# Attention units with all small products behind the gate product, and a third and fourth transposition bank taken from the score banks

## The edit

The gate product of a unit now runs without a break (but for the compressed branch in four units and the scores of unit 1 in unit 0). Behind it come in one stretch all transpositions of the unit, the scores of unit u + 2 and the values of unit u. The third and fourth transposition of an NSA unit no longer wait for the copies of the first two out of banks 4 and 5; they are written into score banks 0 and 2, once the exponentials of unit u + 1 are done. The scores of NSA units are made in the order of banks 1, 3, 0, 2, and those of banks 0 and 2 wait for the copies of the transpositions that lie there. ScalarE makes all four exponentials of unit u + 1, then the gate's tanh, then its copies, then the rounding of the weights. VectorE makes both halves of `factors` before its copies, and `maxima` before `outputs`.

```diff
 def turn_bank(u, i):
-    return 7 if (u, i) == (0, 1) else 4 + i % 2
+    return 7 if (u, i) == (0, 1) else (4, 5, 0, 2)[i]
...
             def scores(l, u):
-                for m in ((0, 1, 2, 3) if kind == "diff" else (0, 2, 1, 3)):
+                for m in ((0, 1, 2, 3) if kind == "diff" else (1, 3, 0, 2)):
+                    if u >= 2 and HEADS_OF[u - 2] == 4 and m in (0, 2):
+                        copied(copy_at(l, u - 2, 2 + m // 2))
...
             def turn(l, u, i):
-                elif copy_before(l, u, i) is not None:
+                elif i < 2 and copy_before(l, u, i) is not None:
                     copied(copy_before(l, u, i))
+                elif i >= 2 and u + 1 < NU:
+                    pe.wait_ge(at_exp, 2 * (l * NU + u + 2))
...
                 for u in range(NU):
-                    if 0 < u < NU - 1:
-                        scores(l, u + 1)
                     if U_CS <= u < U_SEL:
                         turn_cs(u, u - U_CS)
                     if u > 0:
                         pe.wait_ge(sg, l * NGATE + u)
-                    if UNITS[u][0] == "diff":
-                        between = {KT - 2: lambda: (turn(l, u, 0), turn(l, u, 1))}
-                    else:
-                        between = {KT - 3: lambda: (turn(l, u, 0), turn(l, u, 1)), KT - 2: lambda: (turn(l, u, 2), turn(l, u, 3))}
+                    between = {}
                     if U_CS <= u < U_SEL:
                         between[KT - 4] = lambda: values_cs(u, u - U_CS)
                     if u == 0:
                         between[3] = lambda: scores(l, 1)
                     product(W0 + (n_split(B_MERGE) + u), u % RING, gate_bank(u), XH, XL, between)
+                    for i in range(HEADS_OF[u]):
+                        turn(l, u, i)
+                    if u + 2 < NU:
+                        scores(l, u + 2)
                     values(l, u)
...
                 def exps(u, m):                                   # ScalarE
                     if m == 0 and u >= 2:
-                        act.wait_ge(at_av, l * NU + u - 1)
+                        act.wait_ge(at_tr, l * NHEADS + HEADS_BEFORE[u - 1])
...
                 def gate(g):
                     av(GATES[g], ps[:, gate_bank(g), :], ACT.Tanh, scale=0.5).then_inc(sg, 1)
-                    ahead(Q + (B_MERGE + g) // RING, g % RING)
...
                     if more:
                         exps(u + 1, 0)
                         exps(u + 1, 1)
-                    turned(u, 0)
-                    if not nsa:
-                        turned(u, 1)
                     if more:
                         exps(u + 1, 2)
-                    if nsa:
-                        turned(u, 2)
-                    if more:
                         exps(u + 1, 3)
                     gate(u)
+                    turned(u, 0)
+                    turned(u, 2 if nsa else 1)
+                    ahead(Q + (B_MERGE + u) // RING, u % RING)
...
             def turned(l, u, i):                                  # VectorE
-                v.tensor_copy(PT[:, t % 4, 0:W], ps[:, 4 + i % 2, 0:W]).then_inc(at_ptd, 1)
+                v.tensor_copy(PT[:, t % 4, 0:W], ps[:, turn_bank(u, i), 0:W]).then_inc(at_ptd, 1)
...
+                    if u + 1 < NU:
+                        factors(l, u + 1, 1)
                     if UNITS[u][0] != "diff":
                         turned(l, u, 1)
                         turned(l, u, 3)
-                    if u + 1 < NU:
-                        factors(l, u + 1, 1)
-                    outputs(l, u)
                     if u + 2 < NU:
                         maxima(l, u + 2)
+                    outputs(l, u)
```

## What the kernel has to compute

```python
# diff_attention, one block of 128 queries
sc = einsum('bqhmd,bkhmd->bhmqk', q_i, k) * scale          # m = 0, 1
p = softmax(where(kpos <= qpos, sc, -inf))
a = p[:, :, 0] - lam * p[:, :, 1]
o = einsum('bhqk,bkhd->bqhd', a, v)
# nsa_attention, per query block: the selected and the window branch, each
p = softmax(masked scores of the head)
o_branch = p @ v
o = g[0] * o_cmp + g[1] * o_sel + g[2] * o_win
# token_mixing
gates = sigmoid(m_g)                                       # 3 x 1024 columns of x @ w_in
merged = gates[0] * (y_a @ w_branch[0]) + gates[1] * (y_b @ w_branch[1]) + gates[2] * (y_c @ w_branch[2])
```

## Where the time went without the edit

| | before |
|---|---|
| time, median of 3 executions | 3471.9 us (3470.1 to 3473.82) |
| the profiled execution's own time | 3472.64 us |
| its span in the profile | 3470.9 us |
| TensorE (PE) busy | 3429.6 us, 99% of the span |
| VectorE (DVE) busy | 1649.8 us, 48% |
| ScalarE (ACT) busy | 1416.2 us, 41% |
| GpSimd (POOL) busy | 1391.4 us, 40% |
| PE's share of the chain that ended last | 91% |
| granted TensorE clock | 0.999 of full speed |

### Its profile

The page is one execution under the profiler, slowest core; times in us unless marked ns, Lnnn a source line. Parts: engine busy times, 40 slices in busy tenths (PEclk is TensorE's granted clock), DMA queues, the critical chain, the costliest instruction groups (busy, mean ns, idle before and its releaser), DMA issues.

```text
span 3470.9 us, 52494 instructions
## 1 busy us (share of the span) xinstructions
PE 3429.6 (99%) x19196; PEld 2686.3 (77%) x19196; DVE 1649.8 (48%) x2657; ACT 1416.2 (41%) x2843; POOL 1391.4 (40%) x1112
## 2 busy tenths in 40 slices
PE   9999999999999999999999999999999999999999
PEld 7877787888788777888887777788874677868887
DVE  2566667442335765764424742512257874433032
ACT  3245534332333554343325643533317244444232
POOL 4632244444455223544444152444410222424444
PEclk9999999999999999999999999999999999999999
DMA  4421122223234112222233331222233321213222
GB/s 146 125 86 55 55 79 97 97 97 102 97 101 136 50 56 67 94 89 97 97 103 103 103 103 65 88 97 97 97 133 97 86 64 57 97 55 109 97 97 85
DMA packets 105274, 317.43 MB, mean 91 GB/s; under 512 B 27008, under 2 KB 31232, under 8 KB 104192
## 3 DMA queue, kind: packets, MB, share of 16 engines
q1 hardware_dynamic: 93168, 301.00, 26.1%
q10 hardware_dynamic: 11920, 13.85, 1.5%
HBM read 304.32 MB, written 7.34 MB: 90 GB/s over the span
## 4 chain that ended last, share of the span: by engine, by line
PE 91%; DVE 4%; ACT 1%; DVEq 1%; issue 1%; DMA 1%; SPq 0%; POOL 0%; ACTq 0%; POOLq 0%
PE ps L586 24%; PE ps L588 23%; PE ps L587 23%; PE ps L1339 2%; PE ps L1053 2%; PE ps L775 2%; PE ps L627 1%; PE ps L622 1%; PE ps L795 1%; PE ps L820 1%; PE ps L623 1%; PE ps L1123 1%; PE ps L1157 1%; DMA ring<-in_weights 1%; PE ps L1285 1%
## 5 line engine op out<-in xcount | busy, mean ns | idle before, releaser
L3303 POOL TENSOR_TENSOR ring_r<-ring,rounded_r 128x512 fp32r<-128x512 f32 x505 | 669.8, 1326 | 1798.9 <-ACT rounded_r L1618 1790.7
L586 PE MATMUL ps<-source_hi,rounded_r 128*128 128x512 f32 x2360 | 936.0, 397 | 2.7 <-DVE Y_lo L3238 1.9
L587 PE MATMUL ps<-source_hi,ring_r 128*128 128x512 f32 x2360 | 918.9, 389 | 0.0
L1618 ACT ACTIVATE rounded_r<-ring 128x512 fp32r<-128x512 f32 x512 | 323.1, 631 | 1305.8 <-PE ps L588 1144.5
L3305 POOL TENSOR_TENSOR ring_r<-ring,rounded_r 128x512 fp32r<-128x512 f32 x505 | 705.1, 1396 | 0.0
L588 PE MATMUL ps<-X_lo,rounded_r 128*128 128x512 f32 x1456 | 568.1, 390 | 0.0
L586 PEld LDWEIGHTS ps<-source_hi,rounded_r 128*128 128x128 f32 x2360 | 443.3, 188 | 104.1 <-issue 10.9
L587 PEld LDWEIGHTS ps<-source_hi,ring_r 128*128 128x128 f32 x2360 | 443.6, 188 | 89.1 <-issue 1.9
L588 PEld LDWEIGHTS ps<-X_lo,rounded_r 128*128 128x128 f32 x1456 | 273.3, 188 | 58.0
L1619 ACT ACTIVATE rounded_r<-ring 128x512 fp32r<-128x512 f32 x512 | 316.3, 618 | 0.0
L588 PE MATMUL ps<-N_lo,rounded_r 128*128 128x512 f32 x760 | 296.0, 389 | 0.0
(11 more groups left out here) (534 smaller groups left out, 5507.5 us busy)
## 6 DMA issues: line engine op xcount, KB each, us to landing
ring<-in_weights SPq DMA_DIRECT2D x556, 512.0 KB, 3.3
X<-in_x SPq DMA_DIRECT2D x4, 512.0 KB, 6.6
PAIR<-Z ACTq DMA_DIRECT2D x32, 64.0 KB
residual<-X ACTq DMA_DIRECT2D x1, 2048.0 KB, 9.4
X<-residual SPq DMA_DIRECT2D x1, 2048.0 KB, 9.6
ring<-in_weights SPq DMA_DIRECT2D x16, 128.0 KB, 2.7
SWAP<-Z ACTq DMA_DIRECT2D x4, 256.0 KB, 5.9
MEM<-in_mem ACTq DMA_DIRECT2D x1, 1024.0 KB, 4.9
```

The lines of the kernel that those rows point to most:

```text
L586: mm(o, lh, rh, start=start, stop=False)
L587: mm(o, ll, rh, start=False, stop=False)
L1618: av(RH[:, j, FRONT], ring[:, j, FRONT], ACT.Copy).then_inc(w_hi_half, 1)
L3303: nc.gpsimd.tensor_tensor(RL[:, j, FRONT], ring[:, j, FRONT], RH[:, j, FRONT].bitcast(F32), ALU.subtract).then_inc(w_lo_half, 1)
```

## Forecast, written ahead of the run

TensorE was taken to bound the time in the units; 10 us of gain less 8 us of loss was put at a gain of about 2 to 3 us, 3469 us, with a range of 3459 to 3479 us.

## Measured

New time over old: 1.0017, so close to no change.

The changed kernel takes 3479.43 us in the median of 22 executions, against 3472.7 us of the kernel before on the same chips; the ratio is 1.0017, with a 95% interval of 1.0011 to 1.0023. One execution of 3825.88 us, at a granted clock of 0.85 where the others had 0.998 or 0.999, is left out of the ratio. The kernel is slower by about 6 us.

What follows compares the result with a forecast made beforehand.

Steps and rivals of the forecast that it cites:

- 10 us saved on TensorE: TensorE's own sequence: 7 us from fewer returns, about 2 us of transposition waits, perhaps 1 us of score waits.
- 8 us of new waits: Copies lose the gate product as cover: 4 us last two units, 2.5 us qi 0 units, 2 us qi 3 to qi 0.
- each return from a small product to the gate product costs about 0.09 us: TensorE in the units: next matmul follows at 0.32 us, not 0.23 us; 80 returns fewer, 7 us saved.
- the small products (transpositions, scores, values) for unchanged: TensorE in the units: products, transpositions and scores stay the same in number and size.
- The waits removed: Transpositions' waits for copies go: 1.0 us in the first layer, about 2 us in both layers.
- The 1 us more that the prediction hoped to save on waits of scores for exponentials: TensorE's scores: some of their waits for exponentials may go, saving 1 us more.
- the last two units of a layer: No scores follow; values wait for VectorE's last copy, 0.69 us plus some 0.3 us signalling: 4 us in 4 units.
- the scores of a narrow unit (qi 0, 128 keys) follow the transpositions of a wide one (qi 3, 512 keys): Step from qi 3 to the second branch's qi 0 scores: about 0.5 us in 4 units, 2 us lost.
- the NSA units of qi 0: ScalarE's copies follow the tanh; bank 0 free at about 1.2 us, wanted at 0.9 us: 8 units, 2.5 us.
- The rival that was named as the strongest: ScalarE's copies behind the tanh delay most of 48 units by 0.4 us: some 12 us more, 3481 us; slower's chance 0.18.

## Afterwards

### Why the prediction was wrong: the returns to the product cost nothing

The prediction was 3469 us, a gain of 2 to 3 us: 10 us saved on TensorE less 8 us of new waits. The measured time is 3479.43 us against 3472.7 us, a loss of about 6 us, and just outside the range that ended at 3479 us. The new waits were sized well; the saving wasn't there. (The prediction's own terms of loss, 4, 2.5 and 2 us, add up to 8.5 us, so the gain that they give is 1.5 us, not 2 to 3 us.) That the miss was no larger is luck: the old waits that went were 2.8 us more than forecast.

**The main cause.** The copies of the transpositions lost the product that had covered them, which made 7.8 us of new waits, and the unbroken product gave nothing for it. With the transpositions of the last two units alone put back into the product, and ScalarE's copies ahead of its tanh, the kernel was level with the one before (3472.22 us against 3472.0 us, ratio 1.0001, 0.9992 to 1.0010), and so it was with all transpositions put back (3472.35 us). Read from the two traces, the balance of both layers is: new waits +7.8 us, NSA units without waits +2.3 us, old waits of transpositions for copies out of banks 4 and 5 gone, -4.8 us; together +5.3 us, where the attention grew by 5.5 us.

**The step that failed: "each return from a small product to the gate product costs about 0.09 us", 80 returns, 7 us.** The distance of 0.32 us behind the first product matmul after a transposition was read as a cost. That matmul had itself begun early: 8 transpositions took 0.79 us up to it, while in the long stretch each transposition costs 0.11 us (0.53 us for 4, 1.41 us for 12, that is 0.88 us for 8). Early by 0.08 to 0.09 us, late by 0.09 us: the sum is nothing. A kernel with 80 more such returns, and no other difference, was not slower: 3470.59 us against 3472.0 us, ratio 0.9998, with an upper bound of 1.0007 (1.0013 with the 2.2 us of waits given back that the later transpositions hid) where 7.2 us would have been 1.0021. The same plain NSA unit took 10.59 us with two returns and with four.

**What the new sequence costs.** The prediction took the small products (transpositions, scores, values) for unchanged. In a unit that waits for nothing the product fell from 5.86 to 5.57 us, but 12 transpositions rose from 1.15 to 1.41 us, as scores and no longer product matmuls follow them, and the scores with masks from 2.13 to 2.24 us, as NSA values follow them. That is +0.08 us in each of the 28 NSA units with scores behind them, 2.3 us. With the transpositions back inside the product and only the scores moved ahead of the values it was +0.15 us; with the values first again these 0.15 us went, unit by unit, but the time stayed, as VectorE then was too late with its copies, 2 us in each layer.

**The waits removed: 2 us forecast, 4.8 us found.** The list of waits gave 1.0 and 1.5 us for the two layers. Against units of the same width that wait for nothing, the transpositions of the kernel before took 2.2 and 2.6 us too long (1.07 us in unit 17, where ScalarE also loads tables for 1.28 us twice, and 0.28 us in other units of that width). The list counts only time in which TensorE's records show it idle. The 1 us more that the prediction hoped to save on waits of scores for exponentials isn't there: they lie in the diff units, and grew in the list from 0.7 to 1.4 us in layer 1, while those units together took as long as before.

**The new waits: 8 us forecast, 7.8 us found.** In the last two units of a layer the forecast was 1.0 us each and the measure is 0.9 us (10.24 us, and 9.35 us with the transpositions put back), 3.6 us in the 4 units. Where the scores of a narrow unit (qi 0, 128 keys) follow the transpositions of a wide one (qi 3, 512 keys), it was 0.5 us in 4 units and is 0.63 us, 2.5 us in all. In the NSA units of qi 0, where bank 0 waits for a copy that stands behind the tanh, it was 0.3 us in 8 units and is 0.2 us, 1.7 us in all. The rival that was named as the strongest, ScalarE's copies holding up most of the 48 units behind the tanh, isn't what happened: the diff units are even (83.33 us before, 83.34 us after, in layer 1, from the first scores to the first NSA unit's product), and the NSA units of qi 1 and 2 wait for nothing.

**What stays open.** Why the masks take 0.11 us longer when NSA values follow, and why transpositions followed by scores end 0.18 us later than transpositions followed by the product, no run here tells. That the order alone moves them is shown: with the transpositions put back inside the product, 12 of them went from 1.41 to 1.15 us, and with the values ahead of the scores again, the masks went from 0.33 to 0.21 us.

### What to carry to other kernels

A late start behind a switch is no cost by itself: take the distance over the whole switch, from the last matmul that runs at the steady pace to the next one, or put in more such switches and see whether the time moves. Before a cover (here the product over the copies) is taken away, list who worked under it, and where the next cover is missing or too short, the last units above all. A list of idle times can be half of what an engine really loses; compare units of the same shape with and without the wait.

### What the runs showed of the hardware

A 128x128 transposition of 32-bit values has a record of 0.27 us, and in a row of them each adds 0.11 us (1.41 us for 12, 1.84 us for 16). The Trainium skill, "TensorE: Matmul & The Clock Gate", in "Part 4: PE-mode transpose", gives about 275 ns for one 128x128 bf16 transpose in a kernel's context. The records here agree with that as a duration (272 ns in the mean, for 32-bit data), but it is no pace: sums over many have to go by the distance of their starts.

What follows a group changed its length in these traces, by the distance of starts: 4 transpositions took 0.35 us up to a product matmul and 0.53 us up to scores. The four mask matmuls took 0.21 us up to the product and 0.33 us up to NSA values, and 0.23 us up to diff values.
